# Weight matrices of a two-layer decoder trunk, laid out so that each partition's share of a load is one piece of memory

## The chip, the cores and the metric

The kernel runs on one core of one Trainium2 chip. The metric is the device time of one execution, in microseconds (us); the time before is the median of three executions. The core has five engines that run side by side: TensorE (PE in the views, with its weight loads as PEld), VectorE (DVE), ScalarE (ACT), GpSimd (POOL) and SyncE (SP). Loads from HBM into on-chip memory are issued by SP on one queue and carried out by 16 DMA engines.

## The reference, cut to what matters

256 tokens of width 1024 pass through two layers, in float32. Layer 0 is a mixer (an S5 state-space part beside a cross-attention into 256 memory tokens) and a dense SwiGLU of width 2816. Layer 1 is a mixer (block-sparse causal attention beside memory attention) and a mixture of 8 experts, two for each token.

```python
def moe_swiglu(h, w_router, w_gate, w_up, w_down):      # w_gate, w_up (8, 1024, 3584), w_down (8, 3584, 1024)
    ...
    top_vals, top_idx = lax.top_k(logits, TOP_K)        # TOP_K = 2
    ...
    g = lax.ragged_dot(xs, w_gate, group_sizes)
    u = lax.ragged_dot(xs, w_up, group_sizes)
    y = lax.ragged_dot(jax.nn.silu(g) * u, w_down, group_sizes)
```

The other products with a weight matrix are plain `h @ w`: the combined projections `l0_w_in` and `l1_w_in`, the outputs `l0_w_out` and `l1_w_out`, the memory keys and values, the shared keys and values, the gate of the S5 part (`l0_s5_w_glu`) and the dense SwiGLU (`l0_ffn_w_gate`, `l0_ffn_w_up`, `l0_ffn_w_down`). All weights are read once: the experts alone are 352 MB.

## The kernel before, in words

**The ring.** Weights pass through a ring of 7 slots (`NSLOT`) of 4096 floats per partition (`SLOT`), 2 MB each. The list `stream` (line 250) names the loads of everything ahead of the experts in the order of use; each entry is one or two transfers made by `cols` (a block of columns, line 237), `kv_pair` (two 256-column matrices side by side, line 241) or `rows_of` (a block of rows, line 245). A matrix row is put on partition `row % 128`. The list `items` (line 281) names the 21 loads of one expert: gate and up in blocks of 512 columns (`g`, `u`), down in blocks of 512 rows (`d`).

**The loads.** All are issued by SP in program order: `load_static` (line 1058) inside the loop over `stream` (line 1067), then `load_expert` (line 1113). Each first waits until the slot's previous user is done (`used`, `e_used`). SP also issues, in the same order, the loads of `x` and `mem`, the small S5 tables (line 1065), the rearrangement of the S5 input (line 1112), the zeroing of buckets, and for each expert one load of its gathered rows (line 1141) and one store of its result (line 1136). Before an expert's rows can be read, GpSimd scatters the tokens into buckets in HBM (lines 1266 and 1270); SP waits for that once. The eight gain vectors and the S5 constants are issued by ScalarE on a queue of its own (lines 1288 to 1296).

**The experts.** Each of the 21 items is worked on in two halves. ScalarE rounds a half into one of six buffers (`hi`, line 1601, waits for the load), VectorE forms the rest in place (`lo`, line 2093), and TensorE takes three products for each tile (`three`, line 439):

```python
for q, (a, b) in enumerate(((0, 0), (1, 0), (0, 1))):
    last = mm(p, lhsT=xs[a], rhs=ws[b], start=start and q == 0, stop=stop and q == 2, **kw)
```

One expert is 504 such products of 128x128 by 128x512. ScalarE's copy of half n waits until TensorE is done with half n - 6; SP's load of item q waits until TensorE is done with item q - 7.

**The start.** TensorE waits for `x`, transposes it, waits for the gain vectors (`ld_gains`, line 483) and transposes these, runs 12 idle products (line 516), the first half of the input projection (`win0a`, line 517), the transposes of `mem`, and the second half (`win0b`, line 529), into which the transposes of the S5 coefficients are woven. VectorE then works through the S5 matrices (line 1776 and on). The S5 input rows, moved by the 16 transfers of line 1112, are queued on SP behind the load `memkv1`.

Of the kernel before, what the change touches and what calls it, by code (L numbers as in the profile page):

```python
# [7 lines left out]
P = 128  # L8
T = 256
TM = T // P  # L10
D = 1024
KT = D // P
# [6 lines left out]
NE, FFE = 8, 3584  # L19
CAP = 128  # L20
PASSES = -(-T // CAP)
NC_E = FFE // 512
# [3 lines left out]
SLOT = 4096  # L26
# [11 lines left out]
def trunk(nc, w, out):  # L38
# [3 lines left out]
    with ctx:  # L42
# [3 lines left out]
        def S(name):  # L46
            if name not in sems:
                sems[name] = ctx.enter_context(nc.semaphore(name))
            return sems[name]
# [7 lines left out]
        def at(off, *shape, rows=P, row0=0):  # L57
            n = int(np.prod(shape))
            assert off >= RING_END or off + n <= RING_END
            v = ring[row0:row0 + rows, off:off + n] if off < RING_END else work[row0:row0 + rows, off - RING_END:off - RING_END + n]  # L60
            if len(shape) == 2:
                v = v.rearrange("p (a b) -> p a b", a=shape[0])
            if len(shape) == 3:
                v = v.rearrange("p (a b c) -> p a b c", a=shape[0], b=shape[1])
            return v
# [169 lines left out]


        def cols(name, n0, n, kt=KT):
            return [(lambda s: s[:, 0:kt * n].rearrange("p (k n) -> p k n", k=kt),
                     w[name][:, n0:n0 + n].rearrange("(k p) n -> p k n", p=P))]

        def kv_pair(a, b):
            return [(lambda s: s[:, 0:2048].rearrange("p (k n) -> p k n", k=KT), w[a].rearrange("(k p) n -> p k n", p=P)),
                    (lambda s: s[:, 2048:4096].rearrange("p (k n) -> p k n", k=KT), w[b].rearrange("(k p) n -> p k n", p=P))]

        def rows_of(name, r0, r):
            return [(lambda s: s[:, 0:r // P * D].rearrange("p (k n) -> p k n", n=D),
                     w[name][r0:r0 + r, :].rearrange("(k p) n -> p k n", p=P))]

        FCH = [512] * 5 + [256]
        stream = [("win0a", cols("l0_w_in", 0, 512)), ("win0b", cols("l0_w_in", 512, 512)),  # L250
                  ("memkv0", kv_pair("l0_w_mem_k", "l0_w_mem_v")), ("memkv1", kv_pair("l1_w_mem_k", "l1_w_mem_v")),
                  ("glua", cols("l0_s5_w_glu", 0, 512, 6)), ("glub", cols("l0_s5_w_glu", 512, 256, 6)),
                  ("wout0a", cols("l0_w_out", 0, 512)), ("wout0a_hi", []),
                  ("wout0b", cols("l0_w_out", 512, 512)), ("wout0b_hi", [])]
        for c in range(len(FCH) + 1):
            if c < len(FCH):
                stream.append((f"g{c}", cols("l0_ffn_w_gate", 512 * c, FCH[c])))
                stream.append((f"u{c}", cols("l0_ffn_w_up", 512 * c, FCH[c])))
            if c >= 1:
                stream.append((f"d{c - 1}", rows_of("l0_ffn_w_down", 512 * (c - 1), FCH[c - 1])))  # L260
        stream += [("kv", kv_pair("kv_w_k", "kv_w_v")),
                   ("win1a", cols("l1_w_in", 0, 512)), ("win1a_hi", []),
                   ("win1b", cols("l1_w_in", 512, 512)), ("win1b_hi", []),
# [9 lines left out]
        def slot_of(n):  # L273
            return n % 2 if n < 6 else (n - 4) % NSLOT
# [12 lines left out]
        full = [S(f"slot_full{s}") for s in range(NSLOT)]  # L287

        def e_slot(q):
            return slot_of(NA + q)  # L290
# [85 lines left out]
        for name in NAMES:  # L376
            if name[0] in "gud" and name[1:].isdigit():
                c = int(name[1:])
# [670 lines left out]
        def _(sp):  # L1049
# [17 lines left out]
            for n in range(NA):  # L1067
                s = slot_of(n)
# [44 lines left out]
            def load_expert(e, q):  # L1113
                kind, c = items[q]
                slot = at(e_slot(q) * SLOT, SLOT)
                if kind == "d":
                    src = w["l1_moe_w_down"][bass.ds(e, 1), c * 512:(c + 1) * 512, :].rearrange("e (k p) n -> p (e k) n", p=P)
                    sp.dma_start(slot.rearrange("p (k n) -> p k n", n=D), src).then_inc(full[e_slot(q)], 16)
                else:
                    src = w["l1_moe_w_gate" if kind == "g" else "l1_moe_w_up"][bass.ds(e, 1), :, c * 512:(c + 1) * 512] \  # L1120
                        .rearrange("e (k p) n -> p (e k) n", p=P)
                    sp.dma_start(slot.rearrange("p (k n) -> p k n", n=512), src).then_inc(full[e_slot(q)], 16)

# [1 line left out]
            for q in range(NSLOT):  # L1127
                used(max(n for n in range(NA) if slot_of(n) == e_slot(q)))
                load_expert(0, q)

            def rest(turn, i, key):
                for q in range(NSLOT, NI):
                    e_used(turn, q - NSLOT, key)
                    load_expert(i % NE, q)
                    if key == "main" and q == NSLOT + 5:
                        sp.dma_start(results[bass.ds(i, 1)].rearrange("e p d -> p (e d)"), YF).then_inc(S("y_stored"), 16)
                    if q == NSLOT + 2:
                        sp.wait_ge(S("slips"), 2 * TM * 16)
                        sp.dma_start(META, slips[bass.ds(i, 1)].rearrange("e p d -> p (e d)")).then_inc(S("slip"), 16)
                        sp.wait_ge(S("bucket"), 2 * TM * 16)  # L1140
                        sp.dma_start(XROW, buckets[bass.ds(i + 1, 1)].rearrange("e p d -> p (e d)")).then_inc(S("xrow"), 16)
# [3 lines left out]
            def first_items(turn, i, lo, hi, key):  # L1145
                for q in range(lo, hi):
                    e_used(turn, NI - NSLOT + q, key)
                    load_expert((i + 1) % NE, q)
# [1120 lines left out]
```

## Time and profile before

| | |
|---|---|
| Median of three executions | 1416.61 us (1416.27, 1416.61, 1418.1) |
| Profiled execution: span from first to last instruction | 1415.8 us |
| Profiled execution: time around the span | not listed by itself; the median lies 0.8 us above the span |
| Busy share of the span | PE 98%, PEld 82%, DVE 81%, ACT 68%, POOL 7% |
| Mean granted TensorE clock | 0.997 of full speed |
| Bytes moved | 445.97 MB, mean 315 GB/s |
| Time in the experts | about 118.5 us each, from 457 us to 1401 us |

The profile is of one execution on the core. An engine's busy share is an average over stages; a wait is put down to what came last. TensorE's products are pipelined, so that a product's own duration (392 ns for a 128x512 one) is longer than the distance from one to the next. The share of the DMA engines can pass 1, since packets overlap.

### The profile page before, as it was taken

What the parts mean: (1) busy time and instruction counts of PE and PEld (TensorE: products, weight loads), DVE (VectorE), ACT (ScalarE), POOL (GpSimd) and SP (SyncE); (2) the same over time, 40 slices, a digit from 0 to 9 for tenths busy, and PEclk for the clock granted to TensorE, in tenths of its full rate; (3) what the DMA queues carried; (4) which work ended last, traced back from release to release, by engine and by line L of the source; (5) the groups of instructions that cost most, each with busy time, mean ns of one, the idle gap of its engine ahead of it and who ended that gap; (6) DMA issues with size and microseconds to landing.
All of it is one profiled execution on the core that took longest, in us unless ns stands there. A gap on an engine that the chain in (4) does not pass through costs nothing.

```text
span 1415.8 us, 20009 instructions
## 1 busy us (share of the span) xinstructions
PE 1393.3 (98%) x7562; PEld 1165.3 (82%) x7562; DVE 1149.6 (81%) x1153; ACT 965.2 (68%) x938; POOL 104.5 (7%) x122
## 2 busy tenths in 40 slices
PE   7999999999999999999999999999999999999998
PEld 4687899998868788888888888888888888888886
DVE  6885555555777998998898898899889889889985
ACT  5356544443775877877877787787787778777773
POOL 1743000000200500000000000000000000000110
PEclk9999999999999999999999999999999999999999
DMA  8447799543336899999999999999999999999991
GB/s 237 154 75 290 249 346 349 205 163 126 119 120 238 300 397 393 393 396 397 386 392 388 375 376 394 376 365 396 383 364 392 385 372 377 394 377 365 371 370 57
DMA packets 200900, 445.97 MB, mean 315 GB/s; under 512 B 18482, under 2 KB 27568, under 8 KB 200752
## 3 DMA queue, kind: packets, MB, share of 16 engines
q1 hardware_dynamic: 199008, 440.13, 85.4%
q0 software_dynamic: 1280, 4.20, 1.1%
q10 hardware_dynamic: 560, 0.94, 0.3%
q8 instruction: 32, 0.52, 0.2%
q14 instruction: 20, 0.16, 0.0%
HBM read 421.69 MB, written 21.01 MB: 313 GB/s over the span
## 4 chain that ended last, share of the span: by engine, by line
PE 90%; ACT 2%; ACTq 1%; issue 1%; DVE 0%; DVEq 0%
PE bank L442 81%; PE bank L464 3%; PE bank L721 1%; PE bank L546 1%; ACTq L1045 1%; PE bank L672 1%; PE bank L647 1%; ACT work L1441 0%; ACT w_hi L1606 0%; PE bank L929 0%; PE bank L690 0%; PE bank L950 0%; PE bank L905 0%; PE bank L470 0%; PE bank L699 0%
## 5 line engine op out<-in xcount | busy, mean ns | idle before, releaser
L2096 DVE TENSOR_TENSOR w_lo<-ring,w_hi 128x2048 fp32r<-128x2048 f32 x336 | 764.5, 2290 | 94.0 <-ACT w_hi L1606 92.6
L1606 ACT ACTIVATE w_hi<-ring 128x2048 fp32r<-128x2048 f32 x336 | 640.1, 1918 | 119.4 <-PE bank L442 117.2
L442 PE MATMUL bank<-w_hi,xg_hl 128*128 128x512 f32 x1792 | 557.0, 392 | 0.0
L442 PEld LDWEIGHTS bank<-w_hi,xg_hl 128*128 128x128 f32 x1792 | 332.8, 188 | 67.2
L442 PE MATMUL bank<-w_lo,xg_hl 128*128 128x512 f32 x896 | 349.4, 390 | 0.0
L442 PE MATMUL bank<-w_hi,at_hl 128*128 128x512 f32 x896 | 277.5, 391 | 0.0
L442 PEld LDWEIGHTS bank<-w_lo,xg_hl 128*128 128x128 f32 x896 | 168.1, 188 | 35.7
L442 PEld LDWEIGHTS bank<-w_hi,at_hl 128*128 128x128 f32 x896 | 167.0, 188 | 34.0
L442 PE MATMUL bank<-w_lo,at_hl 128*128 128x512 f32 x448 | 174.5, 390 | 0.0
L1969 DVE TENSOR_TENSOR fpart_hl<-ring,fpart_hl 128x1024 fp32r<-128x1024 f32 x66 | 80.5, 1224 | 75.1 <-ACT fpart_hl L1511 74.9
L442 PE MATMUL bank<-ht_hl,fpart_hl 128*128 128x256 f32 x1056 | 128.0, 283 | 0.0
L442 PEld LDWEIGHTS bank<-ht_hl,fpart_hl 128*128 128x128 f32 x1056 | 127.5, 192 | 0.4
L1511 ACT ACTIVATE fpart_hl<-ring 128x1024 fp32r<-128x1024 f32 x66 | 69.4, 1057 | 80.9 <-PE bank L442 80.9
L442 PEld LDWEIGHTS bank<-w_lo,at_hl 128*128 128x128 f32 x448 | 84.1, 188 | 17.7
L464 PE MATMUL bank<-work 128*128 128x128 f32 (+1 forms) x516 | 74.7, 279 | 10.2 <-DMA work<-in_x 6.3
L464 PEld LDWEIGHTS bank<-work 128*128 128x128 f32 (+1 forms) x516 | 62.0, 142 | 24.4 <-issue 11.4
L1643 ACT ACTIVATE at_hl<-bank 128x512 fp32r<-128x512 f32 x56 | 33.5, 598 | 64.4 <-PE bank L464 64.4
L1277 POOL DMA_INDIRECT work<-results,work x4 | 9.2, 2304 | 861.9 <-DMA results<-work 852.9
L442 PE MATMUL bank<-fpart_hl,hid_hl 128*128 128x512 f32 x264 | 60.8, 389 | 0.0
L442 PEld LDWEIGHTS bank<-fpart_hl,hid_hl 128*128 128x128 f32 x264 | 49.2, 188 | 10.0
L1640 ACT ACTIVATE work<-bank 128x512 f32<-128x512 f32 x56 | 33.6, 599 | 25.6 <-PE bank L442 25.5
L442 PE MATMUL bank<-w_lo,ht_hl 128*128 128x512 f32 x160 | 45.0, 399 | 0.0
(269 smaller groups left out, 1039.6 us busy)
## 6 DMA issues: line engine op xcount, KB each, us to landing
ring<-in_l_moe_w_gate SPq DMA_DIRECT2D x56, 2048.0 KB, 9.3
ring<-in_l_moe_w_up SPq DMA_DIRECT2D x56, 2048.0 KB, 9.2
ring<-in_l_moe_w_down SPq DMA_DIRECT2D x56, 2048.0 KB, 9.2
ring<-in_l_ffn_w_gate SPq DMA_DIRECT2D x5, 2048.0 KB, 13.7
ring<-in_l_ffn_w_up SPq DMA_DIRECT2D x5, 2048.0 KB, 16.6
ring<-in_l_ffn_w_down SPq DMA_DIRECT2D x5, 2048.0 KB, 15.5
buckets<-work SPq DMA_DIRECT2D x17, 512.0 KB, 16.4
results<-work SPq DMA_DIRECT2D x17, 512.0 KB, 12.6
```

Source lines behind the costliest of these rows:

```text
L442: last = mm(p, lhsT=xs[a], rhs=ws[b], start=start and q == 0, stop=stop and q == 2, **kw)
L464: return nc.tensor.transpose(o, i, ident[0:rows, 0:rows])
L546: last = mm(p[:, h * 256:(h + 1) * 256], lhsT=src[:, k, m * P:(m + 1) * P], rhs=s[:, h * 2048 + k * 256:h * 2048 + (k + 1) * 256], start=( ...
L647: last = mm(ps[a][:, m * T:m * T + nk], lhsT=q[:, m * P:(m + 1) * P], rhs=k[:, 0:nk], start=(m == 0 and not masked(2 * n + a)), stop=True, ...
L672: last = mm(p[64 * a:64 * a + 64, m0:T], lhsT=heads[2 * n + a][3][:, kt_], rhs=pt_sb[:, (n % 2) * 2 + a, kt_ * T:(kt_ + 1) * T - m0], star ...
L721: last = mm(p[:, 0:T], lhsT=s[:, k * wn + n0:k * wn + n0 + P], rhs=GT6[:, k], start=(k == 0), stop=(k == 5))
L1511: ac(FPART[:, n % NFP, 0], at(slot_of(it) * SLOT + j * PART, PART), ACT.Copy).then_inc(S("f_hi"), 1)
L1606: ac(w_hi(n), at(e_slot(q) * SLOT + j * HALF, HALF), ACT.Copy).then_inc(S("hi"), 1)
L1640: free(ac(SG1[0:CAP], p[0:CAP, :], ACT.Silu), (key, "gu", c, 0))
L1643: ac(AT[FLIP_AT[k] % 2][:, 0].rearrange("p f t -> p (f t)"), p[:, 0:4 * CAP], ACT.Copy).then_inc(S("hi_small"), 1)
L1969: tt(FPART[:, n % NFP, 1], at(slot_of(it) * SLOT + j * PART, PART), FPART[:, n % NFP, 0].bitcast(fp), ALU.subtract).then_inc(S("f_lo"), 1)
L2096: tt(LO[e_slot(q)][:, j * HALF:(j + 1) * HALF], at(e_slot(q) * SLOT + j * HALF, HALF), w_hi(n).bitcast(fp), ALU.subtract).then_inc(S("lo"), 1)
```

## The change

Seventeen weight matrices (all that pass through the ring) are laid out by the host before the launch: for each load, the 128 partitions' shares stand one behind the other, and each share is one contiguous piece. The three helpers and `load_expert` now name that piece. A partition's share of a full load is 4096 floats, 16 KB; before it was 8 pieces of 2 KB (columns), 4 pieces of 4 KB (rows), or 8 pieces of 1 KB for each half of a pair. Which bytes arrive at which place of the ring, the order of the loads, the queue and the waits are the same. The rearrangement itself is done by the host and is not part of the time.

```diff
@@ -235,16 +235,14 @@
 
 
         def cols(name, n0, n, kt=KT):
-            return [(lambda s: s[:, 0:kt * n].rearrange("p (k n) -> p k n", k=kt),
-                     w[name][:, n0:n0 + n].rearrange("(k p) n -> p k n", p=P))]
+            return [(lambda s: s[:, 0:kt * n], w[name][n0 * kt * P:(n0 + n) * kt * P].rearrange("(p x) -> p x", p=P))]
 
         def kv_pair(a, b):
-            return [(lambda s: s[:, 0:2048].rearrange("p (k n) -> p k n", k=KT), w[a].rearrange("(k p) n -> p k n", p=P)),
-                    (lambda s: s[:, 2048:4096].rearrange("p (k n) -> p k n", k=KT), w[b].rearrange("(k p) n -> p k n", p=P))]
+            return [(lambda s: s[:, 0:2048], w[a].rearrange("(p x) -> p x", p=P)),
+                    (lambda s: s[:, 2048:4096], w[b].rearrange("(p x) -> p x", p=P))]
 
         def rows_of(name, r0, r):
-            return [(lambda s: s[:, 0:r // P * D].rearrange("p (k n) -> p k n", n=D),
-                     w[name][r0:r0 + r, :].rearrange("(k p) n -> p k n", p=P))]
+            return [(lambda s: s[:, 0:r // P * D], w[name][r0 * D:(r0 + r) * D].rearrange("(p x) -> p x", p=P))]
 
         FCH = [512] * 5 + [256]
         stream = [("win0a", cols("l0_w_in", 0, 512)), ("win0b", cols("l0_w_in", 512, 512)),
@@ -1113,13 +1111,9 @@
             def load_expert(e, q):
                 kind, c = items[q]
                 slot = at(e_slot(q) * SLOT, SLOT)
-                if kind == "d":
-                    src = w["l1_moe_w_down"][bass.ds(e, 1), c * 512:(c + 1) * 512, :].rearrange("e (k p) n -> p (e k) n", p=P)
-                    sp.dma_start(slot.rearrange("p (k n) -> p k n", n=D), src).then_inc(full[e_slot(q)], 16)
-                else:
-                    src = w["l1_moe_w_gate" if kind == "g" else "l1_moe_w_up"][bass.ds(e, 1), :, c * 512:(c + 1) * 512] \
-                        .rearrange("e (k p) n -> p (e k) n", p=P)
-                    sp.dma_start(slot.rearrange("p (k n) -> p k n", n=512), src).then_inc(full[e_slot(q)], 16)
+                name = {"g": "l1_moe_w_gate", "u": "l1_moe_w_up", "d": "l1_moe_w_down"}[kind]
+                src = w[name][bass.ds(e, 1), c].rearrange("e p x -> p (e x)")
+                sp.dma_start(slot, src).then_inc(full[e_slot(q)], 16)
 
 
 
@@ -2256,10 +2250,35 @@
     from concourse import mybir as _mybir
     from concourse.bass_utils import run_bass_kernel_spmd as _run
 
+    laid = dict(inputs)
+
+    def blocks_of_columns(name, widths):
+        a, n0, parts = _np.asarray(inputs[name]), 0, []
+        for n in widths:
+            parts.append(a[:, n0:n0 + n].reshape(-1, P, n).transpose(1, 0, 2).reshape(-1))
+            n0 += n
+        laid[name] = _np.concatenate(parts)
+
+    for name in ("l0_w_in", "l1_w_in", "l0_w_out", "l1_w_out"):
+        blocks_of_columns(name, (512, 512))
+    for name in ("l0_w_mem_k", "l0_w_mem_v", "l1_w_mem_k", "l1_w_mem_v", "kv_w_k", "kv_w_v"):
+        blocks_of_columns(name, (256,))
+    blocks_of_columns("l0_s5_w_glu", (512, 256))
+    for name in ("l0_ffn_w_gate", "l0_ffn_w_up"):
+        blocks_of_columns(name, [512] * 5 + [256])
+    a = _np.asarray(inputs["l0_ffn_w_down"])
+    laid["l0_ffn_w_down"] = _np.concatenate([a[r:r + 512].reshape(-1, P, D).transpose(1, 0, 2).reshape(-1)
+                                            for r in range(0, len(a), 512)])
+    for name in ("l1_moe_w_gate", "l1_moe_w_up"):
+        a = _np.asarray(inputs[name]).reshape(NE, KT, P, NC_E, 512)
+        laid[name] = a.transpose(0, 3, 2, 1, 4).reshape(NE, NC_E, P, SLOT)
+    a = _np.asarray(inputs["l1_moe_w_down"]).reshape(NE, NC_E, 4, P, D)
+    laid["l1_moe_w_down"] = a.transpose(0, 1, 3, 2, 4).reshape(NE, NC_E, P, SLOT)
+
     nc = _bacc.Bacc("TRN2", target_bir_lowering=False, num_devices=1)
     arrays, w = {}, {}
     for name in _INS:
-        a = _np.ascontiguousarray(inputs[name])
+        a = _np.ascontiguousarray(laid[name])
         arrays["in_" + name] = a
         w[name] = nc.dram_tensor("in_" + name, a.shape, _mybir.dt.from_np(a.dtype), kind="ExternalInput").ap()
     out = nc.dram_tensor("out_x", (1, T, D), _mybir.dt.float32, kind="ExternalOutput").ap()
```

## Rows read from the trace of the kernel before

**Rows 1.** The page: busy tenths of the DMA engines in 40 slices.

```profile
DMA  8447799543336899999999999999999999999991
```

**Rows 2.** The page: chain that ended last, share of the span by line.

```profile
PE bank L442 81%; PE bank L464 3%; PE bank L721 1%; PE bank L546 1%; ACTq L1045 1%; PE bank L672 1%; PE bank L647 1%; ACT work L1441 0%; ACT w_hi L1606 0%; PE bank L929 0%; PE bank L690 0%; PE bank L950 0%; PE bank L905 0%; PE bank L470 0%; PE bank L699 0%
```

**Rows 3.** Waits of PE, 473 to 1401 us: total, times, longest.

```profile
PE bank L464 <- DVE work L2158: 1.0, 1, 1.0
```

**Rows 4.** Waits of SP's queue, 473 to 1401 us.

```profile
SPq L1122 <- PE bank L442: 519.7, 104, 6.4
SPq L1118 <- PE bank L442: 224.4, 52, 5.1
SPq L1141 <- DMA buckets<-work: 11.6, 1, 11.6
```

**Rows 5.** Chain in order of time, two experts: start, us, what.

```profile
710.77 14.99 PE bank L442 x66
...
829.27 15.02 PE bank L442 x66
```

**Rows 6.** Windows, one us of 457 to 463: busy by engine, clock, DMA, GB/s.

```profile
459.00:460.00 1.00, 1.00 (x6) 0.84 (x5) 0.96 (x12) 0.98 (x2) 0.00 (x0) 1.00 0.00 0
```

**Rows 7.** Timeline of SP's queue in the experts: start, duration.

```profile
943.45 0.37 SPq L1122 DMA_DIRECT2D ring<-in_l_moe_w_gate  x1
```

**Rows 8.** The page: DMA issues (last column us to landing), packets, queues.

```profile
DMA packets 200900, 445.97 MB, mean 315 GB/s; under 512 B 18482, under 2 KB 27568, under 8 KB 200752
...
q8 instruction: 32, 0.52, 0.2%
...
ring<-in_l_moe_w_gate SPq DMA_DIRECT2D x56, 2048.0 KB, 9.3
```

**Rows 9.** Waits of PE, 100 to 473 us, the longest.

```profile
PE bank L464 <- DVE ht_hl L1917: 1.6, 3, 0.7
```

**Rows 10.** Waits of PE, 0 to 100 us.

```profile
PE bank L464 <- DMA ring<-in_l_s_b_glu: 0.3, 1, 0.3
```

**Rows 11.** Windows: memory pair, gate and up, down; last columns DMA share, GB/s.

```profile
52.00:55.00 3.00, 3.00 (x16) 2.64 (x15) 2.85 (x9) 0.00 (x0) 2.85 (x5) 1.00 1.09 363
500.00:506.00 6.00, 6.00 (x30) 5.01 (x29) 5.22 (x3) 3.84 (x2) 0.00 (x0) 1.00 1.05 387
509.00:512.00 3.00, 3.00 (x15) 2.48 (x14) 2.54 (x2) 2.61 (x3) 0.00 (x0) 1.00 1.01 412
```

**Rows 12.** Timelines, 0 to 36 us; last, landing of line 1060's first load.

```profile
5.30 0.32 ACTq L1288 DMA_DIRECT2D ring<-in_l_s_b_glu  x1
...
1.73 0.43 SPq L1060 DMA_DIRECT2D ring<-in_l_w_in  x1
...
10.22 0.18 PEld L464 LDWEIGHTS bank<-work,ring 62*128 62x128 f32 x1 [0.66 <-DMA ring<-in_l_s_b_glu]
...
15.18 13.90 PE L507 MATMUL bank<-ring,work 128*128 128x512 f32 x32
...
DMA to landing us min/median/max: 10.5/10.5/10.5
```

**Rows 13.** Timelines and waits, 34 to 103 us.

```profile
39.72 2.74 DVE L1776 TENSOR_TENSOR ring<-bank,ring 128x256 f32<-128x256 f32 x8 [5.09 <-PE bank L464]
...
63.75 1.15 PE L563 MATMUL bank<-work,ring 32*128 32x32 f32 x16 [0.48 <-issue]
...
99.64 0.68 ACT L1419 ACTIVATE ring<-work 64x576 f32<-64x576 f32 x1 [8.98 <-DVE work L1863]
...
ACT ring L1363 <- DMA ring<-work: 9.5, 3, 8.4
```

**Rows 14.** Window with the low clock; chain in order of time.

```profile
448.00:449.00 1.00, 0.36 (x6) 0.36 (x7) 0.87 (x7) 0.02 (x1) 0.00 (x0) 0.50 1.06 389
...
450.42 5.73 PE bank L929 x32
...
350.73 1.75 PE bank L464 x16
```

## Prediction

> **What bounds the kernel now.** I read the page first, then the chain of work that ended last, then the waits of each engine in the expert stage, then the first 100 us, and last the transfers themselves, because the change touches only them.
>
> The DMA digits stand at 9 from slice 14 on [rows 1], so the load queue looks full for two thirds of the span; yet the chain gives 81% of the span to one TensorE line, L442 (three products per weight tile), and names no landing among its costliest lines [rows 2]. Two resources look full, and the whole question is which waits for the other. The waits answer it: from 473 to 1401 us TensorE waited once, 1.0 us, for VectorE [rows 3], while the load queue on SP waited 519.7 + 224.4 = 744.1 us for TensorE to give back a ring slot [rows 4]. TensorE sets the pace and the loads follow it. The pace is regular: a group of 66 products starts at 710.77 and its counterpart one expert later at 829.27, 118.50 us apart, and 66 products take 15.02 us, 228 ns each [rows 5]. In a microsecond in which the DMA engines moved nothing TensorE had 6 of them under way, while ScalarE and VectorE were busy beside it [rows 6]; traffic makes the products no slower than that.
>
> How early is a load? One gate load is issued at 943.45, when its slot comes free [rows 7], and lands 9.3 us later by the median [rows 8], at 952.8. The slot is used again seven items later and an item takes 118.50 / 21 = 5.64 us, so TensorE needs it about 6 x 5.64 = 33.9 us after the issue. ScalarE, whose copies run up to six half items ahead, may want it after about 3.5 x 5.64 = 19.7 us. The load is some 10 us early for ScalarE and 24 for TensorE.
>
> Between 100 and 473 us TensorE waited for no landing either; the longest of its waits there, 1.6 us in three pieces, is for VectorE [rows 9]. Only the first 16 us hold landings that set the path: `x`, which stands ahead of all that is changed, and the last of the small gain vectors, for which TensorE waits 0.3 us [rows 10].
>
> **The change, part by part.** Bytes and issues stay: the same 168 expert loads and the same loads before them, on the same queue, in the same order, behind the same waits. What changes is the piece. A gate or up load was 1024 pieces of 2 KB, a down load 512 of 4 KB; each becomes 128 of 16 KB. The 256-column pairs went in 1 KB pieces and now go in 8 KB.
>
> *Transfer rate.* With the queue full, it moved 363 GB/s in a stretch of 1 KB pieces (the second memory pair), 387 in one of gate and up pieces, 412 in one of down pieces [rows 11]. Per engine (a sixteenth) a piece takes 1024 / 22.7 = 45, 2048 / 24.2 = 85 and 4096 / 25.8 = 159 ns. The last two give (159 - 85) / 2048 = 0.036 ns per byte and some 11 ns per piece. A 16 KB piece is then 11 + 592 = 603 ns, 27.2 GB/s per engine, 435 in all. That is my value, an estimate from these rows: 2.097 MB in 4.8 us instead of 5.4 (gate, up) or 5.1 (down). The trace has next to no piece of 8 KB or more (200752 of 200900 packets are smaller), so the lower bound comes from the nearest row of such pieces: instruction loads, 32 packets of 0.52 MB together, 16 KB each, 0.2% of 16 engines' span, 45 us, or 1.4 us each, 11.6 GB/s per engine [rows 8]. They have another destination; I keep that for a rival.
>
> What are 0.3 to 0.6 us per load worth? They are added to a lead of 10 us: nothing, while TensorE holds the slots. If that cover went and the loads set the pace, the most they could give is 21 x 0.6 = 12.6 us per expert, 101 us; but TensorE has 1.0 us of waits to give back [rows 3]. Experts: 0.
>
> *Issue on SP.* The issue at 943.45 takes 0.37 us [rows 7]; it is off TensorE's path. At the start SP's issues behind `win0a` may go out sooner, when fewer pieces stand in the queue. `win0a` itself, issued at 1.73, lands 10.5 us later, at 12.2, and is first multiplied at 15.18 [rows 12], so 0.6 us less is hidden by the products ahead of it. Both 0.
>
> *The row transfers behind `memkv1`.* The 16 transfers for the S5 groups stand behind that pair in the SP queue, which now leaves at 435 instead of 363 GB/s: 2.1 MB in 4.8 instead of 5.8 us, so the rows arrive 1 us earlier. ScalarE waits 9.5 us for them; but TensorE, which needs what is made of them, stands idle only 0.48 us at 63.75, and the list that sets this stretch is VectorE's, from 39.72 (released by TensorE) to 99.6, where ScalarE has waited 8.98 us for it [rows 13]. Gain 0, at most 0.48 us.
>
> *Small transfers beside large pieces, at the start.* ScalarE's queue carries eight gain vectors, the last issued at 5.30. Its landing lets TensorE go on at 10.22 [rows 12]; a fixed list follows (the idle products, `win0a`, the first half of `win0b`, the coefficients that release VectorE at 39.72 [rows 13]). A delay here is handed on to the end in full. The vectors share the DMA engines with `win0a`, in flight from 1.73 to 12.2. If an engine finishes a 16 KB piece before it turns to the other queue, the vectors crawl until `win0a` is through. Upper bound: they arrive with it, at 12.2 - 0.6 = 11.6, 1.4 us late. Lower bound: all of TensorE's wait goes, -0.3 [rows 10]. The trace cannot say how a long piece is shared; I take +0.5, the middle.
>
> The Trainium skill, "DMA: Bandwidth & Descriptors", section on queues, rings and completion order, has each engine change between queues only at packet borders. By that rule the upper bound holds, if a piece is a packet, and the sum would be +1.4 us; if pieces were cut finer it would be -0.3. No row here separates the two.
>
> *The same at the buckets.* GpSimd's scatters write the buckets while a load is in flight; SP waits 11.6 us for them once [rows 4], and TensorE waits for none of the loads behind [rows 3]. Larger pieces may stretch that by the length of the one load in flight, 5 us; the lead of 24 us covers it. If the lead were gone, it would cost up to 5 us.
>
> *Sum* against the profiled execution: 1415.8 + 0.5 = 1416.3 span. The median of the three timed runs, 1416.61, lies 0.8 above that span, so 1417.1 in the measure of the runs.
>
> **The rivals.**
>
> *Faster: landings set the pace after all.* For it: the DMA digits [rows 1]. Against it: [rows 3 to 5]. If it held in full, the expert stage would go to the rate of the loads: an expert moves 21 x 2.097 MB + 1.05 MB (one row block in, one out) = 45.1 MB, at 435 GB/s 103.7 us; TensorE's own 118.5 forbids it. What is left is waits that the view doesn't name; at 0.5 us per expert, four of the 118.50 [rows 5] in all: 1412.6.
>
> *Slower: the long pieces move slowly.* An expert needs 45.1 MB / 118.5 us = 380 GB/s. Below that the loads become the bound, and every per cent costs 9.5 us of the 8 x 118.5 = 948. At the instruction row's 11.6 x 16 = 186 GB/s the stage takes 8 x 45.1 / 0.186 = 1940 us, the whole about 2400; at 370 GB/s it is 1442. Against it: the rate grew with every step from 1 to 4 KB [rows 11].
>
> *Slower: the start.* The 1.4 us above, together with a change of TensorE's clock. The granted clock read 0.50 (the 1.2 GHz level) from 448 us on, when TensorE was busy 0.36 of a microsecond; the 32 gather products there took 5.73 us, where 16 products of the same shape take 1.75 at the upper level [rows 14], so 32 would take 3.5 and the stretch cost 2.2. A shifted idle time can add such a stretch elsewhere: 1416.6 + 1.4 + 2.2 = 1420.2; this decides once start and stretch together pass 2.8 us. It can also remove the one: 1416.6 + 0.5 - 2.2 = 1414.9.
>
> *The new layout isn't read in one piece.* If the queue still cuts 16 KB into small pieces, nothing changes: 1416.6, inside the forecast for another reason.
>
> **How the numbers follow.** This measurement cannot tell less than about 0.2%, 2.8 us, from no change (the three runs span 1.8). Forecast, with the uncut-layout case and the lost stretch: 0.76, own range 1414.9 to 1418.0. Faster by hidden waits: 0.11. Start with a stretch: 0.09. Slow pieces: 0.04. Predicted time 1417.1; range 1413.6 to 1420.4, which takes in both ends of the start and part of the faster case, and leaves out the slow pieces. Faster 0.11, same 0.76, slower 0.13.
>
> **What would show it.** Packets over 8 KB in place of 2 KB ones, and landings under 9.3 us, show the rate. The same 118.5 us per expert and the same 228 ns per product show that nothing was waiting; SP's waits for TensorE should not shrink. The time at which TensorE passes the gain vectors (10.22 before) and at which VectorE starts (39.72 before) shows the start. I am wrong if TensorE waits for weights in the experts, if its products change their length, or if the granted clock shows another low stretch.

## The result, and the profile after

Nine executions of the changed kernel gave a median of 1423.78 us (1420.24 to 1427.1), nine of the kernel before on the same chip 1417.82 us (1415.23 to 1418.69). The ratio is 1.0046, 95% interval 1.0034 to 1.0058: slower by more than the 0.2% that this measurement can tell, and outside the range. The profiled execution took 1426.78 us with a span of 1425.0 us, 9.2 us more than the span of 1415.8 before; it is among the slower ones, and the median difference is 6.0 us.

First the transfers. From the page: packets, the load queue, the three expert loads (last column the median from issue to landing).

```profile
DMA packets 52420, 445.97 MB, mean 313 GB/s; under 512 B 18482, under 2 KB 18608, under 8 KB 26544
...
q1 hardware_dynamic: 50528, 440.13, 81.0%
...
ring<-in_l_moe_w_gate SPq DMA_DIRECT2D x56, 2048.0 KB, 9.7
ring<-in_l_moe_w_up SPq DMA_DIRECT2D x56, 2048.0 KB, 9.5
ring<-in_l_moe_w_down SPq DMA_DIRECT2D x56, 2048.0 KB, 9.9
```

The same bytes go in 52420 packets instead of 200900 [rows 8], so the layout is read in long pieces. Next the windows: one stretch of 60 us early in the experts, when the ring is filled again and the queue is never empty (columns as in [rows 11]).

```profile
520.00:580.00 60.00, 60.00 (x276) 49.68 (x275) 53.05 (x30) 44.06 (x29) 0.00 (x0) 1.00 1.01 428
```

428 GB/s, against 387 to 412 in the full stretches before [rows 11] (394 over the like 60 us, 510 to 570). Now what TensorE and SP waited for in the experts, 483 to 1411 us, and the chain in order of time.

```profile
PE bank L462 <- DVE work L2152: 1.0, 1, 1.0
```

```profile
SPq L1116 <- PE bank L440: 791.1, 157, 6.5
SPq L1135 <- DMA buckets<-work: 11.8, 1, 11.8
```

```profile
719.92 15.02 PE bank L440 x66
...
838.44 15.02 PE bank L440 x66
```

An expert takes 838.44 - 719.92 = 118.52 us, as before [rows 5]; TensorE's only wait is again 1.0 us [rows 3]; SP waits 791.1 us for TensorE instead of 744.1 [rows 4]. The faster transfers became longer waits of the load queue. But the group at 719.92 stood at 710.77 before: 9.15 us are lost ahead of the experts. So to the start: issue of the last gain vector, then TensorE, then VectorE, then the landing of line 1058's first load, `win0a` (columns as in [rows 12]; the last line is minimum, median, maximum over the two loads of that line in the first 30 us, of which `win0a` is the longer).

```profile
5.44 0.32 ACTq L1282 DMA_DIRECT2D ring<-in_l_s_b_glu  x1
...
14.18 0.36 PE L462 MATMUL bank<-work,ring 62*128 62x62 f32 x1 [4.41 <-DMA ring<-in_l_s_b_glu]
14.48 5.49 PE L468 MATMUL bank<-work 128*128 128x128 f32 x24
19.76 14.01 PE L505 MATMUL bank<-ring,work 128*128 128x512 f32 x32
...
44.42 2.74 DVE L1770 TENSOR_TENSOR ring<-bank,ring 128x256 f32<-128x256 f32 x8 [8.66 <-PE bank L462]
...
DMA to landing us min/median/max: 8.3/9.7/11.2
```

TensorE waits 4.41 us for the gain vectors instead of 0.3 [rows 10] and passes them at 14.18 instead of 10.22; `win0a` is multiplied at 19.76 instead of 15.18 [rows 12]; VectorE starts at 44.42 instead of 39.72 [rows 13]. That is 3.96, 4.58 and 4.70 us: half of the 9.2. The step from 3.96 to 4.58 is the 24 idle products behind the vectors, 5.49 us instead of 4.82; the granted clock read 0.50 from 13.2 to 20 us. That the clock made them slower is not shown: they took 5.11 us at a clock of 1.00 in a run below (S5 loads late). The other half is two later stretches of TensorE's lower clock level that the profiled execution before did not have. Windows of 1 us at their places (clock third from the right), then pieces of the chain, after and before.

```profile
70.00:71.00 1.00, 0.75 (x7) 0.51 (x6) 1.00 (x4) 1.00 (x3) 1.00 (x2) 1.00 0.81 344
72.00:73.00 1.00, 1.00 (x8) 0.67 (x6) 1.00 (x4) 0.74 (x2) 0.84 (x2) 0.50 1.02 430
...
123.00:124.00 1.00, 1.00 (x4) 0.76 (x3) 0.00 (x0) 1.00 (x1) 0.00 (x0) 0.50 0.72 279
```

```profile
109.42 5.46 PE bank L688 x96
...
122.50 4.46 PE bank L719 x12
```

```profile
101.64 5.46 PE bank L690 x96
...
114.71 2.83 PE bank L721 x12
```

The clock falls to 0.50 (1.2 GHz) at about 71 us, when TensorE had been busy 0.75 of a microsecond in short groups, and again at about 122.4. From VectorE's start to L688 it took 109.42 - 44.42 = 65.00 us, before 101.64 - 39.72 = 61.92: the first stretch cost 3.08. The twelve products of L719 took 4.46 us where the same twelve took 2.83 before: the second cost 1.63. So 4.70 + 3.08 + 1.63 = 9.41, and the first long group of products (72 of L440, ahead of layer 0's second half) begins at 175.66 instead of 166.25, 9.41 later. From there to the end both kernels take the same: 1249.3 and 1249.6 us.

### The profile page after: what moved, and what is told of

The parts are those of the page before. It is cut to its first block, busy times and chain, and to the rows that moved or that the text cites. A ratio compares the mean times of both kernels' runs of the same rounds, so it can differ in the third digit from the quotient of the medians.

```text
span 1425.0 us, 19981 instructions
## 1 busy us (share of the span) xinstructions
PE 1398.4 (98%) x7562; PEld 1169.6 (82%) x7562; DVE 1149.7 (81%) x1153; ACT 965.7 (68%) x938; POOL 102.6 (7%) x122
## 2 busy tenths in 40 slices
DMA packets 52420, 445.97 MB, mean 313 GB/s; under 512 B 18482, under 2 KB 18608, under 8 KB 26544
## 4 chain that ended last, share of the span: by engine, by line
PE 89%; ACT 2%; ACTq 1%; issue 1%; DVE 0%; DVEq 0%
PE bank L440 81%; PE bank L462 3%; PE bank L719 1%; PE bank L544 1%; ACTq L1043 1%; PE bank L670 1%; PE bank L645 1%; ACT work L1435 0%; ACT w_hi L1600 0%; PE bank L927 0%; PE bank L688 0%; PE bank L948 0%; PE bank L903 0%; PE bank L468 0%; PE bank L697 0%
## 5 line engine op out<-in xcount | busy, mean ns | idle before, releaser
L440 PE MATMUL bank<-w_hi,xg_hl 128*128 128x512 f32 x1792 | 557.1, 392 | 0.0
L440 PEld LDWEIGHTS bank<-w_hi,xg_hl 128*128 128x128 f32 x1792 | 332.8, 188 | 67.2
L440 PE MATMUL bank<-w_lo,xg_hl 128*128 128x512 f32 x896 | 349.6, 390 | 0.0
L440 PE MATMUL bank<-w_hi,at_hl 128*128 128x512 f32 x896 | 277.6, 391 | 0.0
L440 PEld LDWEIGHTS bank<-w_lo,xg_hl 128*128 128x128 f32 x896 | 168.2, 188 | 35.7
L440 PEld LDWEIGHTS bank<-w_hi,at_hl 128*128 128x128 f32 x896 | 167.0, 188 | 34.0
L440 PE MATMUL bank<-w_lo,at_hl 128*128 128x512 f32 x448 | 174.6, 390 | 0.0
L440 PE MATMUL bank<-ht_hl,fpart_hl 128*128 128x256 f32 x1056 | 128.0, 283 | 0.0
L440 PEld LDWEIGHTS bank<-ht_hl,fpart_hl 128*128 128x128 f32 x1056 | 127.5, 192 | 0.4
L440 PEld LDWEIGHTS bank<-w_lo,at_hl 128*128 128x128 f32 x448 | 84.1, 188 | 17.6
L462 PEld LDWEIGHTS bank<-work 128*128 128x128 f32 (+1 forms) x516 | 63.8, 145 | 24.0 <-issue 11.2
L440 PE MATMUL bank<-fpart_hl,hid_hl 128*128 128x512 f32 x264 | 60.8, 390 | 0.0
L440 PEld LDWEIGHTS bank<-fpart_hl,hid_hl 128*128 128x128 f32 x264 | 49.2, 188 | 10.0
L440 PE MATMUL bank<-w_lo,ht_hl 128*128 128x512 f32 x160 | 45.0, 399 | 0.0
## 6 DMA issues: line engine op xcount, KB each, us to landing
results<-work SPq DMA_DIRECT2D x17, 512.0 KB, 14.2
```

The costliest lines, as they stand in the source:

```text
L462: return nc.tensor.transpose(o, i, ident[0:rows, 0:rows])
```

## The experiments

All ratios are against executions of the kernel before on the same chip, timed beside it. Four kernels (`win0a` in 8 KB, the S5 loads late, and the two of the question on a gain at the start) ran on a second chip, where the kernel before took 1417.18 us, the others on the first. In the diffs, `in_pieces(name, n0, pc)` loads one 512-column block in pieces of `pc` floats, the host having laid that block out so.

**Is it `win0a` alone?** One kernel makes the change for `win0a` only, the other for all but `win0a`, whose pieces stay at 2 KB.

```
 # the kernel before
-stream = [("win0a", cols("l0_w_in", 0, 512)), ("win0b", cols("l0_w_in", 512, 512)),
+stream = [("win0a", in_pieces("l0_w_in", 0, 4096)), ("win0b", in_pieces("l0_w_in", 512, 512)),
```

> The kernel before, with only the first load, win0a, in 16 KB pieces; every other load as before. Start theory (the long pieces of win0a hold up the gain vectors on ScalarE's queue, TensorE passes them near 14.2 us instead of 10.2, and the fixed list behind hands that on): the whole loss, 1420 to 1427 us, TensorE past the gain vectors at 13.5 to 14.5. Rival, the loss is spread over all 168 expert loads or over other stages: no loss, 1415 to 1419 us. Rival, the low-clock stretches come by themselves and not from the start: 1415 to 1419, too.

Measured: 1422.26 us (1419.39 to 1425.54, 6 runs), ratio 1.0037, interval 1.0021 to 1.0053.

```
 # the changed kernel
-stream = [("win0a", cols("l0_w_in", 0, 512)), ("win0b", cols("l0_w_in", 512, 512)),
+stream = [("win0a", in_pieces("l0_w_in", 0, 512)), ("win0b", cols("l0_w_in", 512, 512)),
```

> The changed kernel with win0a back in 2 KB pieces, all other loads in long ones. Start theory: the loss is gone, 1415 to 1419 us, TensorE past the gain vectors at 10 to 10.5, VectorE starting near 39.7. Spread-out rival: nearly the whole loss stays, 1420 to 1427. If the other long pieces gain anything, it shows here as less than the 1417.8 of before; I expect at most 1 us.

Measured: 1418.09 us (1415.52 to 1420.89, 11 runs), ratio 1.0004, interval 0.9994 to 1.0013. TensorE's timeline, first with only `win0a` whole, then with all but `win0a`:

```profile
14.07 0.36 PE L469 MATMUL bank<-work,ring 62*128 62x62 f32 x1 [4.17 <-DMA ring<-in_l_s_b_glu]
```

```profile
11.03 0.36 PE L467 MATMUL bank<-work,ring 62*128 62x62 f32 x1 [1.07 <-DMA ring<-in_l_s_b_glu]
```

One load of 2 MB out of all carries 0.37 of the 0.46%, and the rest 0.04%, which is no measurable part: by the interval, all other loads together, the 168 of the experts included, cost at most 0.13% and give at most 0.06%. One step of the second expectation missed: TensorE passes the vectors at 11.03 and not at 10 to 10.5, and VectorE starts at 40.58 and not near 39.7. Why is open. `win0a` has 2 KB pieces here as before, and executions with identical loads differ by half a microsecond too: the vectors' last packet moved at 9.76 us in the kernel before and at 10.31 in the same kernel with only TensorE's order changed (the question on a gain at the start, below).

**Is it the length of the piece?** The changed kernel with `win0a` in pieces of 8 KB and of 4 KB.

```
+stream = [("win0a", in_pieces("l0_w_in", 0, 2048)), ...     # 8 KB; 1024 for 4 KB
```

> The changed kernel with win0a in 8 KB pieces. If the gain vectors take turns with whole pieces, 16 turns at 0.3 us are about as long as win0a itself, so they still arrive with its end: TensorE passes them at 13 to 14.2. If the delay grew with the size of a piece without such a cap, half the delay of 16 KB: near 12.2.

> The changed kernel with win0a in pieces of 4 KB. Theory (one piece of the other queue goes ahead of each small piece, so the delay grows with the piece): TensorE passes the gain vectors between the 11.0 us of 2 KB and the 13.5 of 8 KB, about 11.5 to 12.7. Rival (it is the number of pieces outstanding or the one-piece layout itself that matters): within 0.4 us of 11.0 or of 13.5. One time only, 1417 to 1422.

One time each: 1420.88 and 1416.1 us. TensorE's timeline, 8 KB and then 4 KB:

```profile
13.54 0.36 PE L467 MATMUL bank<-work,ring 62*128 62x62 f32 x1 [3.63 <-DMA ring<-in_l_s_b_glu]
```

```profile
11.51 0.27 PE L467 MATMUL bank<-work,ring 62*128 62x62 f32 x1 [1.27 <-DMA ring<-in_l_s_b_glu]
```

The time at which TensorE passes the gain vectors is 11.03, 11.51, 13.54 and 14.18 us for 2, 4, 8 and 16 KB, one execution each. Pieces of 8 KB cost nearly as much as those of 16 KB, so it is not the single piece per partition that matters, and the 8 KB time lies in the range expected for vectors that arrive with `win0a`'s end. The step from 2 to 4 KB alone shows little: it is 0.48 us, less than the 0.81 between the two kernels with 2 KB (10.22 and 11.03). Why the step from 4 to 8 KB is the largest comes with the next question.

How the vectors travel shows in ScalarE's queue (q10) by windows of 1 us: its packets, their MB, their share. In the kernel before, 9 to 10 us, after which no row of q10 follows:

```profile
q10 hardware_dynamic: 16, 0.00, 1.7%
```

In the changed kernel, 10 to 11, 11 to 12 (with all packets of that microsecond) and 12 to 13 us:

```profile
q10 hardware_dynamic: 21, 0.01, 2.3%
...
DMA packets 1817, 0.13 MB, mean 133 GB/s; under 512 B 1770, under 2 KB 1817, under 8 KB 1817
q10 hardware_dynamic: 96, 0.02, 12.6%
...
q10 hardware_dynamic: 3, 0.00, 0.3%
```

Between 5 and 9 us 197 packets of this queue left in the kernel before, beside pieces of 2 KB; in the changed kernel 89, beside 16 KB. From 9 to 11 they left at 11 and 21 per us; from 11 us on no packet of 8 KB or more starts, and 96 leave in one microsecond. Finer windows put the last of them at 9.76 us before and 12.06 us after.

**What holds the signal after the last packet?** The last packet moves at 12.06 us, yet TensorE goes on at 14.18, 2.1 us later; in the kernel before it was 10.22 - 9.76 = 0.5 us. In these 2.1 us the DMA engines work on the S5 loads, thousands of 64-byte pieces that stand behind `win0a`. Here only `win0a` is whole and those loads are issued later.

```
 # the kernel before with win0a whole
-                if n == 0:
-                    ... load(braw[...], "ld_b")      # four S5 loads behind win0a
 ...
                         sp.dma_start(MEMR[:, m], w["mem"][0, m * P:(m + 1) * P, :]) ...
+                    ... load(braw[...], "ld_b")      # behind win0b and the memory rows
```

> The kernel before, with win0a in 16 KB pieces and the four S5 input-matrix loads (64-byte pieces, which stand right behind win0a) issued after mem instead, so that win0b in 2 KB pieces stands behind win0a. Theory, the gain vectors wait only for the long pieces of win0a: TensorE passes them near 12 (the last of their packets travels at 12.0 to 12.5 in the runs so far). If it is the burst of 64-byte pieces behind win0a that holds their completion for the 1.5 to 2 us between the last packet and 14.1: also near 12. If neither, because the completion itself is slow behind long pieces: still 13.5 to 14.5.

Measured, one time: 1419.75 us. TensorE's timeline, and ScalarE's queue from 12 to 12.5 us:

```profile
13.20 0.36 PE L469 MATMUL bank<-work,ring 62*128 62x62 f32 x1 [3.30 <-DMA ring<-in_l_s_b_glu]
```

```profile
q10 hardware_dynamic: 7, 0.00, 1.2%
```

The last packet of that queue moves at 12.26 us, and the signal follows 0.9 us later: 13.20 instead of the 14.07 with `win0a` whole and nothing else changed, where it took 2.1 us (from 11.98). The expectation is not met as it was written, near 12 by both theories and 13.5 to 14.5 by the rival; 13.20 lies between. By these two executions, on two chips, the S5 pieces behind `win0a` are worth 0.87 us and `win0a` the other 3 us (14.07 - 10.22 = 3.85 in all); as executions with identical loads differ by half a microsecond, the 0.87 is rough.

The piece lengths show the same two parts. The last packet moves at 10.5, 11.0, 11.5 and 12.1 us for 2, 4, 8 and 16 KB, and from there to TensorE it takes 0.6, 0.5, 2.0 and 2.1 us. So the packets are late in small steps, and most of the large step from 4 to 8 KB is the signal. The first 64-byte piece starts at 11.3, 10.9, 10.5 and 10.4 us: the last packet moves ahead of them at 2 KB, as they begin at 4 KB, and in their midst at 8 and 16 KB.

**Does it help to issue the vectors first?** ScalarE issues the eight gain vectors ahead of the three S5 constants.

```
 # the changed kernel, ScalarE's block
-            load(lam_r ...); load(lam_i ...); load(ldt ...)
             for r, name in (...): load(grow[r:r + 8, :], ..., "ld_gains")
             load(grow[G_BGLU:G_BGLU + 6, :], ..., "ld_gains")
+            load(lam_r ...); load(lam_i ...); load(ldt ...)
```

> The changed kernel, in which ScalarE issues the eight gain vectors ahead of the three S5 constants, so that most of them travel before win0a's pieces are in flight. Start theory: TensorE passes the gain vectors at 9.8 to 10.5, the loss is gone, 1415 to 1419 us; the S5 constants land late instead (near 12 instead of 10), which VectorE's slack of 5 to 8 us ahead of its first wait for TensorE hides. Spread-out rival: 1420 to 1427.

Measured: 1420.22 us (1418.7 to 1423.57, 11 runs), ratio 1.0023, interval 1.0014 to 1.0032.

```profile
11.71 0.27 PE L462 MATMUL bank<-work,ring 62*128 62x62 f32 x1 [2.07 <-DMA ring<-in_l_s_b_glu]
```

Only half met. The vectors come 2.5 us sooner than 14.18, not by 10.5, and the constants come late instead: ScalarE waits 3.4 us for them, and VectorE starts at 41.84. Within the slow queue the order here only chose who waits.

**Does the late landing matter in itself?** The changed kernel with the 12 idle products (24 rows in the timeline) ahead of the wait for the vectors instead of behind it.

```
+            idle_products(5, 12)
             pe.wait_ge(S("ld_gains"), 16 * 8)
 ...
-            idle_products(5, 12)
             proj_half("win0a" ...
```

> The changed kernel, in which TensorE runs its 12 idle products before it waits for the gain vectors and not after. The vectors still land late, near 14. Start theory: they no longer hold up a list with 5 us of filler in it, so win0a is multiplied first at 15 to 16 instead of 19.8, no low-clock stretch follows at 13 to 20 us because TensorE isn't idle from 10 to 14, and the time is 1416 to 1420 us. Rival, low-clock stretches come by themselves: still 1420 to 1427, with stretches below 100 us.

Measured: 1418.47 us (1416.27 to 1419.98, 11 runs), ratio 1.0009, interval 0.9998 to 1.0019.

```profile
9.70 3.15 PE L468 MATMUL bank<-work 128*128 128x128 f32 x24
13.95 0.27 PE L462 MATMUL bank<-work,ring 62*128 62x62 f32 x1 [1.10 <-DMA ring<-in_l_s_b_glu]
15.50 4.96 PE L506 MATMUL bank<-ring,work 128*128 128x512 f32 x11 [1.28 <-ACT work L1325]
```

The vectors are as late as in the changed kernel, but work of 3 to 5 us now lies beside their wait, VectorE starts at 40.12, and most of the loss is gone. The 24 products take 3.15 us here, 131 ns each, and 5.49 us, 229 ns each, at 14.48 in the changed kernel, where the clock reads 0.50. The clock alone does not account for that: they took 4.82 us in the kernel before, at 1.00.

**Is there a gain to be had at the start?** The same move of the idle products, once with `win0a` at 2 KB and all else long, once in the kernel before.

> win0a in 2 KB pieces, all other loads in long ones, and the 12 idle products ahead of the wait for the gain vectors. Start theory: the vectors land at 10 to 11, behind the idle products (9.7 to 13); win0a is multiplied first near 14, VectorE starts 0.5 to 1.5 us before the 39.7 of before, and the time is 1415 to 1417.5, below both kernels by 0 to 2 us. If the long pieces are worth something elsewhere, it beats the next kernel, which has them not; I expect them equal within 1 us.

Measured: 1419.12 us (1415.61 to 1422.24, 12 runs), ratio 1.0007, interval 0.9993 to 1.0021.

> The kernel before, with nothing changed but the 12 idle products ahead of the wait for the gain vectors. Start theory: the vectors land at 10 to 10.5; win0a is multiplied first near 14, and the time is 1415 to 1417.5. Equal within 1 us to the kernel with the long pieces, if these are worth nothing once the start is repaired; slower by 2 us or more, if they are worth something.

Measured: 1417.41 us (1414.85 to 1422.47, 12 runs), ratio 1.0000, interval 0.9987 to 1.0014. The first missed its 1415 to 1417.5; the second lies in that range, level with the kernel before. They were to be equal within 1 us; the 1.7 between them is inside the spread. No version of this kind beats it.

**Does a queue of its own make the difference?** The eight vectors go on SyncE's queue, behind `x` and ahead of `win0a`, in the changed kernel and in the one before.

```
 # SyncE's block, behind the loads of x
+            for r, name in (...): load(grow[r:r + 8, :], ..., "ld_gains")
+            load(grow[G_BGLU:G_BGLU + 6, :], ..., "ld_gains")
             for n in range(NA):       # win0a is the first of these
 # and the same lines out of ScalarE's block
```

> The changed kernel with the eight gain vectors issued by SyncE behind x and ahead of win0a, in the same queue, instead of by ScalarE. Theory (a 16 KB piece holds up only what travels in another queue): win0a is issued some 3 us later, at about 4.9, while x still moves; the vectors travel ahead of it, TensorE passes them without a wait at about 9.9 us and win0a is there by 13.5; VectorE starts at 39 to 40.5, median 1415.5 to 1419, ratio 0.999 to 1.001 against the kernel before. Rival one (the small 64-byte pieces of the S5 loads hold up the landing signal too, whatever the queue): TensorE passes the vectors at 11 or later, median above 1419. Rival two (the delay of win0a's issue costs as much as it gives): TensorE waits for win0a at 15 to 18, VectorE starts at 42 or later, median 1420 or more.

> The kernel before with the same move of the eight gain vectors to SyncE's queue. Both theories: the wait of 0.3 us goes and ScalarE starts up to 3 us sooner; TensorE passes the vectors at 9.9 us; median 1415 to 1418. If it is win0a's later issue that costs, TensorE waits for win0a and the median is 1419 or more.

Measured: the changed kernel with the move 1417.34 us (1414.96 to 1419.03, 11 runs), ratio 0.9986, interval 0.9974 to 0.9997; the kernel before with it 1418.7 us (1415.98 to 1422.52, 12 runs), ratio 0.9998, interval 0.9985 to 1.0011. The timelines of SP, TensorE and VectorE with the move in the changed kernel:

```profile
4.49 0.36 SPq L1058 DMA_DIRECT2D ring<-in_l_w_in  x1
...
9.83 0.36 PE L462 MATMUL bank<-work,ring 62*128 62x62 f32 x1
...
13.79 13.90 PE L505 MATMUL bank<-ring,work 128*128 128x512 f32 x32
...
39.01 2.74 DVE L1770 TENSOR_TENSOR ring<-bank,ring 128x256 f32<-128x256 f32 x8 [6.27 <-PE bank L462]
```

TensorE passes the vectors at 9.83 without a wait. `win0a` is issued 2.8 us later, which costs little: its first piece moves at 5.5 us here and at 5.1 in the kernel before, behind `x` in both. It is multiplied 1.4 us sooner than in the kernel before [rows 12], 0.4 us of that by the vectors and 1.0 by the idle products, which took 3.83 us instead of 4.82. The theory is met, but for a ratio just below its 0.999, and both rivals fall. The kernel before with the move is slower than its expected 1415 to 1418, and TensorE waits 0.20 us for `win0a` there; against the kernel before it is level. Whether the small lead of 0.14% is real was tried once more with the same kernel:

> The same kernel as gains_same_queue once more, to tell whether its small lead over the kernel before is more than the spread of the runs. If the long pieces give something back once the start is mended, the ratio is again 0.997 to 0.9995, with an interval below 1. If TensorE's products alone set the time from 40 us on, as the waits say, the ratio is 0.9995 to 1.001: VectorE starts 0.7 us earlier than before and no more is to be had.

Measured: 1417.33 us (1414.9 to 1420.37, 12 runs), ratio 0.9997, interval 0.9982 to 1.0011. No lead that holds: the repair brings the changed kernel level with the one before and not past it.

**All profiled executions side by side.** From the timelines and from windows of 1 us: when TensorE passes the vectors, when VectorE starts, when the 72 products of L440 begin, at which us a low clock began before that, and the span. One execution each; sorted by the start of VectorE.

| kernel | vectors | VectorE | 72 products | low clock from | span |
|---|---|---|---|---|---|
| changed | 14.18 | 44.42 | 175.66 | 13, 71, 122 | 1425.0 |
| only `win0a` whole | 14.07 | 43.76 | 171.99 | 70 | 1419.4 |
| S5 loads late | 13.20 | 42.99 | 169.40 | none | 1418.0 |
| `win0a` 8 KB | 13.54 | 42.48 | 169.29 | 13 | 1419.1 |
| vectors first | 11.71 | 41.84 | 168.32 | 13 | 1418.0 |
| all but `win0a` | 11.03 | 40.58 | 167.05 | none | 1417.3 |
| idle products first | 13.95 | 40.12 | 166.86 | none | 1414.5 |
| before, idle products first | 13.86 | 40.03 | 170.24 | 67 | 1418.9 |
| before | 10.22 | 39.72 | 166.25 | none | 1415.8 |
| `win0a` 4 KB | 11.51 | 39.28 | 165.77 | none | 1414.3 |
| before, same queue | 9.83 | 39.10 | 168.46 | 115 | 1418.4 |
| changed, same queue, again | 9.88 | 39.05 | 167.21 | 114 | 1416.9 |
| changed, same queue | 9.83 | 39.01 | 167.38 | 114 | 1417.0 |
| 2 KB, idle products first | 12.79 | 38.95 | 165.35 | none | 1415.2 |

Without a low clock between the third and the fourth column their difference is 126.4 to 126.8 us in all eight executions; with one it is 128.2 to 130.2 (five executions), with two 131.2. So what is lost by VectorE's start is handed on in full, and a low-clock stretch adds 1.6 to 3.7 us to it. Such stretches come in kernels with no delay at all, those with the vectors in the same queue among them.

Does the change make them likelier? The mean granted clock of each execution says more than one profile of each kernel. It is 0.997 in the profiled execution before, whose one low stretch ahead of the last microseconds is that at the bucket gathers, and 0.991 in the changed one, which has three more. It was 0.995 or less in 6 of 9 executions of the changed kernel and in 4 of 6 with only `win0a` whole, but in 21 of 90 of the kernel before, in none of 11 with all but `win0a`, none of 11 with the idle products first and 2 of 23 with the vectors in the same queue. So it is more frequent in the two kernels whose TensorE stands idle for 4 us at the vectors, in 10 of 15 executions. Where in an execution it lies is known for the profiled ones alone, and what links it to the wait is not shown. At one and the same clock the changed kernel is still the slower one: spans of 1418.5 and 1418.9 us at 0.996 and of 1422.0 and 1422.3 at 0.993, where the kernel before had means of 1417.25 (eight executions) and 1420.27 (six).

## Why the prediction was wrong, point by point

**The step that failed** is the term "Small transfers beside large pieces, at the start". It stood in the sum with +0.5, the middle of -0.3 and +1.4; it measured 14.18 - 10.22 = 3.96 at TensorE, beyond its upper bound too, and 4.70 at VectorE. (Of the 6.7 us between the forecast 1417.1 and the median, 1.2 are the kernel before, 1417.82 in these nine executions and 1416.61 in the first three.) Three things in the term were off. First the choice: the mechanism of the upper bound (a long piece is finished before the other queue has its turn, the vectors crawl until `win0a` is through) is the one that the queue's rows bear out, 89 packets of the vectors from 5 to 9 us beside 16 KB pieces and 197 beside 2 KB, and no row spoke for the middle. The rule of the Trainium skill that was weighed there, "DMA: Bandwidth & Descriptors", section on queues, rings and completion order, has an engine change queues only at packet borders; these counts agree, with a 16 KB piece as one packet. Second the end of the crawl: it was put at `win0a`'s landing, at 11.6, 0.6 us sooner than before. `win0a`'s last pieces in fact started close to 11 us in both kernels, its landing came at 1.73 + 11.2 = 12.9, and the vectors' own rest moved until 12.06: 12.06 - 9.76 = 2.30 us late. Third the signal, for which the sum had no term: from the last packet to TensorE it took 2.12 us instead of 0.46, 1.66 more. 2.30 + 1.66 = 3.96, the delay that was measured. About 0.9 us of it came back when the 64-byte pieces were moved away.

**The rival that came true** is "Slower: the start", given 0.09, with 1420.2. Its form was right, a delay plus a low-clock stretch, and its price of 3.6 too low: 4.70 + 4.71 in the profiled execution, 6.0 in the medians. The last of the prediction's own signs of being wrong, another low stretch, came with it. How the 6.0 divides between delay and clock is only bounded: low clock is more frequent in the changed kernel, and at equal clock its executions are still some 1.4 to 1.9 us longer (4.4 in the one execution at 0.997). This is a rough split, since the stretch from 13 us lowers the reading like the others but falls on idle products.

**Right** were these steps. The experts gain nothing: 118.52 us each, one wait of 1.0 us, SP's waits longer by 47 us. The rate: 435 GB/s was estimated and 428 came; from 520 to 580 us the load queue's 1756 packets took 100.3% of 16 x 60 us, 963 us, and as 192 of all packets there are small and hardly count, the 1564 or so of 16 KB took about 615 ns each, an estimate from that row beside the 603 predicted. The rival of slow long pieces falls with that. The layout is read in long pieces. The clock at the bucket gathers falls as before, at 457 instead of 448. The buckets cost SP 11.8 us instead of 11.6, with no effect. The other loads ahead of the experts cost nothing that can be measured: 1.0004.

**A second miss, without cost:** landings in the experts were to come in under 9.3 us and came at 9.5 to 9.9. Over one expert, 950 to 1068 us after and 940 to 1058 before, the gate rows are (up: 9.0 and 7.9; down: 9.4 and 8.0):

```profile
ring<-in_l_moe_w_gate SPq DMA_DIRECT2D x7, 2048.0 KB, 9.4
```

```profile
ring<-in_l_moe_w_gate SPq DMA_DIRECT2D x7, 2048.0 KB, 8.0
```

Where SP waits for slots and the queue is short, a load in long pieces landed 1.1 to 1.4 us later; where the queue is full, at 520 us, the loads moved faster. The cause stays open; the lead of 10 us that the prediction worked out covers it.

## What to carry to other kernels

Before lengthening the pieces of a load, look for what travels in another queue at the same time and who waits for it: here one 2 MB load, in flight beside eight vectors of 3 to 4 KB, decided the result of a change to some 400 MB. What helped here was to put the small transfer in the same queue, ahead of the long one, or its wait behind work that can run without it. Where the engine that sets the pace waits for no load, a faster load only lengthens the load queue's own waits.

## What the runs showed of the hardware

- A small transfer in one queue was slowed by long pieces in the other: passed at 10.2 and 11.0 us beside pieces of 2 KB, at 11.5, 13.5 and 14.2 beside 4, 8 and 16 KB. In the same queue, ahead of them, it cost nothing (9.83).
- From the vectors' last packet to TensorE's next step went 2.0 to 2.2 us where that packet moved amid 64-byte pieces of the other queue (four executions), 0.5 to 0.6 us where it moved ahead of them or as they began (three), and 0.9 us where they came later (one).
- TensorE's 24 idle products took between 2.94 and 5.49 us at the start of these kernels. The granted clock read 0.50 in the slowest and in two of 4.24 and 4.27 us, but not in those of 4.82 to 5.11 us.
- Runs of one kernel spread by up to 8 us, 0.6% (1414.48 to 1422.71 for the kernel before on the second chip). Over 90 executions of the kernel before the span follows the mean granted clock: 1412.7 to 1415.6 us at 0.999, 1419.7 to 1420.9 at 0.993.
